# Two small unused tiles shift the residual stream and the normed activations by 32 bytes in SBUF

**Profiler page.** How to read it: one execution, slowest core, us unless ns; L and a number is a source line. 1 busy time by engine, 2 the same in 40 slices (tenths; PEclk the granted TensorE clock), 3 DMA queues, 4 the chain that set the end, 5 groups by cost and what they waited for, 6 DMA issues and landing times.

```text
span 2250.1 us, 39099 instructions
## 1 busy us (share of the span) xinstructions
PE 2195.8 (98%) x13971; PEld 1964.5 (87%) x13971; DVE 1650.3 (73%) x1920; ACT 1246.0 (55%) x1666; POOL 716.0 (32%) x547
## 2 busy tenths in 40 slices
PE   8999998999999999999999999999999999998998
PEld 6888998888888899899888888999888888887887
DVE  7876887887787667666887787644887688686873
ACT  5654654665665444454665466454665466445662
POOL 3431662442342211211343243200342244222432
PEclk9999999999999999999999999999999999999999
DMA  6665743665566544444466566544566566533662
GB/s 202 195 205 185 240 157 96 185 202 183 183 188 210 168 151 148 143 147 149 150 194 210 162 190 212 161 137 135 163 192 200 165 193 203 170 105 115 193 212 96
DMA packets 371155, 387.89 MB, mean 172 GB/s; under 512 B 11334, under 2 KB 366031, under 8 KB 371056
## 3 DMA queue, kind: packets, MB, share of 16 engines
q1 hardware_dynamic: 357104, 369.14, 52.7%
q10 hardware_dynamic: 13952, 17.41, 2.4%
HBM read 376.02 MB, written 10.49 MB: 172 GB/s over the span
## 4 chain that ended last, share of the span: by engine, by line
PE 84%; DVE 7%; issue 3%; ACT 2%; POOL 2%; ACTq 0%; DMA 0%; POOLq 0%; DVEq 0%
PE ps L789 42%; PE ps L790 22%; PE ps L743 3%; PE ps L745 3%; PE ps L744 3%; DVE wlo L1584 2%; DVE xg L1602 1%; PE ps L946 1%; PE ps L833 1%; PE ps L900 1%; PE ps L835 1%; PE ps L834 1%; PE ps L764 1%; PE ps L766 1%; PE ps L765 1%
## 5 line engine op out<-in xcount | busy, mean ns | idle before, releaser
L789 PE MATMUL ps<-xg,whi 128*128 128x512 f32 x2816 | 986.7, 395 | 10.2 <-DVE xg L1602 6.5
L1584 DVE TENSOR_TENSOR wlo<-raw,whi 128x1024 fp32r<-128x1024 f32 (+2 forms) x652 | 901.0, 1397 | 124.9 <-ACT whi L1213 124.8
L1213 ACT ACTIVATE whi<-raw 128x1024 fp32r<-128x1024 f32 (+2 forms) x652 | 720.9, 1114 | 229.8 <-PE ps L790 146.5
L790 PE MATMUL ps<-xg,wlo 128*128 128x256 f32 x2816 | 786.8, 279 | 0.0
L789 PEld LDWEIGHTS ps<-xg,whi 128*128 128x128 f32 x2816 | 528.5, 188 | 136.7 <-issue 8.3
L790 PEld LDWEIGHTS ps<-xg,wlo 128*128 128x128 f32 x2816 | 531.9, 189 | 0.2
L789 PE MATMUL ps<-hT,whi 128*128 128x512 f32 x1408 | 488.5, 392 | 0.0
L790 PE MATMUL ps<-hT,wlo 128*128 128x256 f32 x1408 | 393.5, 280 | 0.0
L789 PEld LDWEIGHTS ps<-hT,whi 128*128 128x128 f32 x1408 | 264.2, 188 | 58.4
L2113 POOL TENSOR_TENSOR gate_r<-gate,r 128x512 f32<-128x512 f32 x88 | 189.5, 2153 | 296.2 <-DVE gate L1662 296.2
L790 PEld LDWEIGHTS ps<-hT,wlo 128*128 128x128 f32 x1408 | 264.4, 188 | 0.0
(11 more groups left out here) (254 smaller groups left out, 3094.2 us busy)
## 6 DMA issues: line engine op xcount, KB each, us to landing
raw<-in_ffn_w_in SPq DMA_DIRECT2D x352, 512.0 KB, 3.5
raw<-in_ffn_w_out SPq DMA_DIRECT2D x64, 768.0 KB, 5.0
raw<-in_ffn_w_out SPq DMA_DIRECT2D x64, 640.0 KB, 5.0
raw<-in_w_kv SPq DMA_DIRECT2D x48, 512.0 KB, 4.3
raw<-in_a_w_in SPq DMA_DIRECT2D x32, 512.0 KB, 4.5
raw<-in_b_w_q SPq DMA_DIRECT2D x24, 512.0 KB, 3.9
raw<-in_sb_w_qkv SPq DMA_DIRECT2D x24, 512.0 KB, 4.2
bias_by_distance<-bias_rows ACTq DMA_DIRECT2D x12, 768.0 KB, 4.7
```

What stands on the lines that cost most here:

```text
L789: nc.tensor.matmul(out, whi[:, par, w], both, start=first and k == 0, stop=False)
L790: mm = nc.tensor.matmul(out[:, 0:T], wlo[:, par, w], both[:, 0:T], start=False, stop=last and k == total - 1)
L1213: nc.scalar.activation(whi[:, par, off:off + size], raw[:, 2 * par + half, :size], ACT.Copy).then_inc(hi_done, 1)
L1584: nc.vector.tensor_tensor(wlo[:, par, off:off + size], raw[:, 2 * par + half, :size], whi[:, par, off:off + size].bitcast(F32), ALU.subtra ...
```

**Starting point.**

| tiles | start past a multiple of 128 bytes |
|---|---|
| raw, whi, wlo | 0 |
| x, xg, xk_hi, xk_lo, cst, gains | 0 |
| r, ms, r0, newton, sq, acc | 32 |
| hT, gate, h and the other large tiles of the stages | 32 |

**Task.**

```python
def swiglu(x, w_in, w_out):
    gate, up = jnp.split(x @ w_in, 2, axis=-1)
    return (jax.nn.silu(gate) * up) @ w_out

for layer in range(DEPTH):
    h = h + FFN_RES_SCALE * swiglu(rms_norm(h, ffn1_norm[layer]), ffn1_w_in[layer], ffn1_w_out[layer])
    hn = rms_norm(h, mix_norm[layer])
    ...
    h = h + FFN_RES_SCALE * swiglu(rms_norm(h, ffn2_norm[layer]), ffn2_w_in[layer], ffn2_w_out[layer])
```

**Change tried.** Two tiles that nothing reads or writes are created: one of 32 bytes per partition ahead of x, one of 96 bytes behind xk_lo. x, xg, xk_hi and xk_lo, with the early tiles that share the place of xk, begin 32 bytes later; cst and all that follows begin 128 bytes later. raw, whi and wlo stay. No instruction is added, removed or reordered.

```diff
@@ -208,6 +208,7 @@
     raw = sb("raw", [P, 4, HALF])
     whi = sb("whi", [P, 2, SLOT], F32R)
     wlo = sb("wlo", [P, 2, SLOT], F32R)
+    shift = sb("shift", [P, 8])
     x = sb("x", [P, KC, T])
     xg = sb("xg", [P, KC, 2, T], F32R)
     xg_hi, xg_lo = [xg[:, :, n, :] for n in range(2)]
@@ -229,6 +230,7 @@
     last.close()
     xk_hi = sb("xk_hi", [P, KC, T], F32R)
     xk_lo = sb("xk_lo", [P, KC, T], F32R)
+    shift_rest = sb("shift_rest", [P, 24])
     CONSTS = CONST_AT["hg_mask"][0]
     cst = sb("cst", [P, CONSTS])
     gains = sb("gains", [P, GAIN_ROWS])
```

**Outcome.** The kernel needs nearly the same time, 0.35% less.

| | before | after |
|---|---|---|
| median | 2255.2 us (2249.56 to 2261.61, 20 runs) | 2245.52 us (2244.51 to 2251.04, 20 runs) |
| ratio | | 0.9965, 95% interval 0.9956 to 0.9973 |
| profiled execution | 2251.88 us, span 2250.1 us | 2249.74 us, span 2247.9 us |

The kernel became 0.35% faster, some 8 us. The prediction's likeliest case was no change. The ratio is that of the mean times, 2247.2 and 2255.1 us. The profiled execution of after lies 4 us above its median because its granted clock was lower than in most of its runs (mean 0.990, against 0.993 in the quickest).

A forecast was written before the change was run, and what follows sets the result against it. The prediction took TensorE to bound the kernel, busy for 98% of the span. Its only kind of term, access cost at the new start, summed to 0 us of 2254.9, so it took 2254 us, range 2246 to 2261 us.

The forecast's parts named there:

- likeliest case: Whole kernel: 2254 us, no change from 2254.9 us; chance 0.68 of ending within 0.2%.
- TensorE sets the time: Whole kernel: TensorE, busy 98% of the span with 84% of the wait chain, bounds it; only its pace or holdups count.
- Each operation should cost at 32 what it costs at 0: Reads and writes of the moved tiles: same cost at either start, as products on xg and hT showed; 0 us.
- the sum of 0 us: Whole kernel: the only kind of term, read or write cost at the new start, adds 0 of 2254.9 us.
- the 0.7 ns a matmul: Some 9,000 products on xg or xk: each might pay 0.7 ns more, 6 us, ending at 2261 us; slower had chance 0.15.
- the compared stretch: Steady back-to-back products on xg, 233 matmuls in 40 us, set against 203 in 35 us on hT: one pace.
- A clash of reads between weights and activations that both start at 0: TensorE products on xg: the shift would end the clash; no size given, not seen in the rows; faster had chance 0.17.

**Why the time fell while no change was forecast.**

**The main cause.** TensorE loads one operand of a matmul, mostly weights from whi and wlo, while it streams the other, mostly activations, and its pace depends on the distance between their starts within 128 bytes. Before, both began at 0; the change put xg and xk 32 bytes from the weights. With x, xg and xk moved so, and all large tiles behind them left at their addresses, the kernel took 2245.39 us, 0.9958 times the time before. With the weights moved by 32 bytes as well, so that both began at one place again, it took 2271.14 us, 1.0079 times. With the weights at 32 and all activations at 64, every place new and the distance 32, TensorE went at the pace of the changed kernel (117.2 ns between narrow products, 346.7 ns for a wide pair). The gain has two parts.

- **Narrow products.** The 256-column products on xg and xk came 119.8 and 119.7 ns apart before, 117.1 and 117.6 after. Between two traces at the same mean clock (0.993), the kernel before without a slow stage and the kernel with all at distance 32, the span went from 2246.7 to 2242.7 us: 4.0 us. Of this 3.5 us lie in the mixers, and 0.6 us in the first pairs of the wide stages, which ran at 353 ns in four of the eight before. The steps between the narrow products, those on the attention outputs included, gave 7.8 us, summed over the mixers; over half came back as waits, 2.4 us of it at the ends of the dilated attention's slots (a slot is one load of weights). The chain of waits of that stage fits with it: TensorE's narrow lines (12.3, 12.0 and 12.0%) shrink to 7.8, 7.6 and 7.6%, "issue" grows, and GpSimd's squares enter with 7.3%.

The chain that ended last, 770 to 1040 us (inside the dilated attention), of the kernel before and then of the kernel with every distance at 32:

```profile
by line: issue 14.2%; PE ps L743 12.3%; PE ps L745 12.0%; PE ps L744 12.0%; PE ps L946 9.0%; DVE dl_S L1882 5.7%; DVE wlo L1584 4.8%; ACT dl_S L1417 4.6%; ACT whi L1213 3.9%; PE ps L766 2.8%; PE ps L765 2.8%; PE ps L764 2.8%; PE ps L985 2.5
```

```profile
by line: issue 17.0%; PE ps L949 8.9%; PE ps L746 7.8%; PE ps L747 7.6%; PE ps L748 7.6%; POOL sq L2183 7.3%; DVE dl_S L1885 5.7%; DVE wlo L1587 4.8%; ACT dl_S L1420 4.6%; ACT whi L1216 3.9%; PE ps L988 2.8%; PE ps L961 2.3%; DVE dl_q L1858
```

- **Wide products.** In the feed-forwards a 512-column and a 256-column matmul go in pairs. Before, a stage of them on xg could take up a pace of 353.3 ns a pair instead of 346.7, after the interruption for the norm's sum, and keep it to its end, at 2.3 us a stage. Two traces of the same program show one such stage and none, and its times reach from 2248 to 2261 us. In the traces with a distance of 32 there is none at all. What remains of the 8 us beside the 4.0 is put down to this part: some two slow stages in a mean execution before. It is an estimate from the difference; only the two traces were counted. A lower clock hides some of the gain: the eleven runs of the changed kernel with a mean granted clock of 0.991 or more took 2244.5 to 2245.8 us, some 10 us under the mean before, which would be two to three slow stages.

**Point by point.**

- *TensorE sets the time, and only its pace or what holds it up can count.* This held: the changed kernel has the same instructions, VectorE's operations have the same times (692 and 691 ns), and with x left in its old place, and xg, xk and the tiles behind them moved, the time was 2245.02 us.
- *Each operation should cost at 32 what it costs at 0, because hT at 32 runs like xg at 0.* This is the step that failed, and with it the sum of 0 us. It looked at wide products alone, in one stretch of one stage, and there the two paces are indeed the same (346.7 ns a pair; so the 0.7 ns a matmul that was feared to make the end slower was an effect of counting). The narrow products, over 3,000 of them on xg and xk, weren't set against those on the attention outputs, which lay at 32 with the same weights. The starts in the trace of before tell it: at the full clock they came 116.8 to 118.7 ns apart on the four attention outputs and 119.8 on xg. The means give only a hint: weight loads for narrow products took 193 ns on xg and 188 ns on the output of the dilated attention, but 201 ns on that of the sliding-window attention, part of which ran at a lower clock (0.97 from 2000 to 2100 us). Nor was one stage of xg set against another: at the full clock the sixth feed-forward had 228 matmuls in 40 us, the compared stretch of the first 233.

Groups of instructions of the kernel before, weight loads of narrow products on xg and on the outputs of the sliding-window and the dilated attention:

```profile
L744 PEld LDWEIGHTS ps<-xg,whi 128*128 128x128 f32 x576 | 111.1, 193 | 2.0 <-issue 1.9
...
L834 PEld LDWEIGHTS ps<-sw_oT,whi 128*128 128x128 f32 x64 | 12.9, 201 | 0.0
...
L834 PEld LDWEIGHTS ps<-dl_oT,whi 128*128 128x128 f32 x64 | 12.0, 188 | 0.0
```

Busy time by stretch of the kernel before, 1600 to 1640 us, in the sixth feed-forward:

```profile
1600.00:1640.00 40.00, 40.00 (x228) 34.68 (x227) 33.78 (x33) 27.20 (x38) 18.04 (x12) 1.00 0.63 196
```

- *A clash of reads between weights and activations that both start at 0 should show as a lower pace on xg than on hT, and doesn't.* The cause was named and then put aside by the same comparison. It does show, in the narrow products always and in the wide ones in some stages of some executions. That the reads themselves clash isn't shown by any run; what is shown is that the pace goes by the distance of the starts, for the wide products at distance 0 not by it alone.
- *2254 us, the likeliest case, within 2246 to 2261 us.* The likeliest case missed by the 0.35%. The measured ratio put on the 2254.9 us of before gives 2247.0 us, inside the range near its lower end; the median of the 20 runs, 2245.52 us, lies half a microsecond below it. No term of the sum led there: that the range holds the 2247.0 us is owed to its width.

The Trainium skill, page "TensorE: Matmul & The Clock Gate", section "Back-to-back issue gap", says that in a stream of weight loads and matmuls both set the spacing of the matmuls; the trace fits with it, with 117 to 120 ns where 256 columns at 2.4 GHz are 106.7 ns. The Trainium skill, page "SBUF — State Buffer", section "Who interferes with whom", gives TensorE two independent read ports, one for the moving operand and one for weight loads. Taken by itself, that would let the distance of two operands change nothing; here it moved the narrow products by 2.7 ns and a pair of wide ones by 6.6 ns, and the measurement decides.

**What stays open.** Why the 128-byte move of the large tiles alone, with xg at the place of the weights, made seven of eight stages slow where the kernel before had none or one, at 1.0055 times the time; and which pace a stage takes up. In the traces at distance 0 the pace changes only where the stream of pairs is interrupted: with the 128-byte move alone four stages ran fast up to the norm's sum and slow behind it. Distances that aren't multiples of 32 bytes weren't tried. Nor is it shown why the changed kernel's clock is lower in more of its runs: a mean of 0.990 or less in nine of 20, and in six of twelve with every distance at 32, against two of the 43 runs of the kernel before that stand beside the experiments.

**What to carry to other kernels.**

Where TensorE sets the time and every matmul loads new weights, the place of the weights and of the activations within 128 bytes is a tuning knob that costs no instruction: here a distance of 32 bytes gave the best time; 0 was slow for narrow and unsteady for wide products, and 64 as good as 32 for narrow but the worst for wide ones. Measure the distance between the starts of matmuls by shape, by operand and by stage; means over pipelined matmuls and one steady stretch hide it. And when a small tile is added anywhere, measure again, also the products whose operands stay where they were: 128 bytes behind xk_lo cost 0.55% here, in the stages on xg, which hadn't moved.

**What the runs showed of the hardware.**

- The pace of TensorE went by the distance of activations from weights within 128 bytes. Distance 0: narrow products on xg 119.8 ns, pairs of wide ones 346.7 or 353.3 ns. 32: 117.2 and 346.7. 64: 117.0 and 353.3. 96: 119.5 and 350.0. Which operand is loaded counts too: at 64 products that load the weights came 117.4 ns apart, those that load the activations 115.6.
- A stream of pairs at distance 0 keeps its pace until it is interrupted: in both traces of before the sixth feed-forward ran at 353.3 ns a pair up to the two matmuls for the norm's sum; behind them it went on at 353.3 ns to its end in the first trace and at 346.7 in the second.
- The faster kernel doesn't keep the same clock in every run. Nine of its 20 runs had a mean granted clock of 0.990 or less and took 2248.8 to 2251.0 us, the eleven others, at 0.991 or more, 2244.5 to 2245.8 us.
